# Issuing the odd-numbered weight chunks of the expert stage from ScalarE's queue

**Trace summary.** One profiled execution on the slowest core, in us unless ns is written; L12 is line 12 of the kernel. 1 busy time (PEld: TensorE's weight loads), 2 busy tenths in 40 slices (PEclk: granted clock), 3 DMA queues, 4 the chain that ended last, 5 costly groups with the idle time before them and its releaser, 6 DMA issues. The chain is left out here.

```text
span 3539.0 us, 34401 instructions
## 1 busy us (share of the span) xinstructions
PE 3196.0 (90%) x11192; PEld 1424.6 (40%) x11192; DVE 1861.4 (53%) x4137; ACT 1112.9 (31%) x2999; POOL 877.7 (25%) x796
## 2 busy tenths in 40 slices
PE   8999999999999997989899879998888988877776
PEld 7565343434334433443344323343334444422222
DVE  7743112111221127676776777668764487667664
ACT  1241111110110114444444544445333124434333
POOL 0000000000000003444444444445440024444442
PEclk9999999999999999999999999999999999999999
DMA  9737999999999999999999999999997169999998
GB/s 406 323 144 296 426 427 426 422 419 425 410 428 428 399 427 394 413 421 421 414 416 417 419 421 411 407 421 411 421 403 296 68 278 402 421 421 416 411 419 333
DMA packets 155585, 1370.05 MB, mean 387 GB/s; under 512 B 18335, under 2 KB 18847, under 8 KB 23950
## 3 DMA queue, kind: packets, MB, share of 16 engines
q0 software_dynamic: 111360, 805.46, 55.2%
q1 hardware_dynamic: 44046, 562.36, 38.0%
HBM read 1366.60 MB, written 1.15 MB: 386 GB/s over the span
## 5 line engine op out<-in xcount | busy, mean ns | idle before, releaser
L3103 PE MATMUL ps<-sb_arena,sb_diag 128*128 128x512 f32 x3072 | 1487.6, 623 | 285.6 <-ACT sb_diag L3078 284.5
L1884 POOL DMA_INDIRECT sb_arena<-in_uv,sb_idx x768 | 865.0, 1126 | 2302.1 <-PE ps L3103 1067.2
L3033 DVE SCALAR_TENSOR_TENSOR sb_arena<-sb_arena,sb_H 128x1024 f32<-128x1024 f32 x768 | 941.2, 1226 | 583.6 <-DMA sb_arena<-in_uv,sb_idx 389.0
L3103 PEld LDWEIGHTS ps<-sb_arena,sb_diag 128*128 128x128 f32 x3072 | 562.1, 195 | 1161.4 <-ACT sb_diag L3078 610.1
L1545 PE MATMUL ps<-sb_ring,sb_arena 128*64 128x512 f32 x3072 | 674.4, 594 | 3.6 <-DMA sb_ring<-in_moe 3.6
L3069 ACT ACTIVATE sb_act<-sb_dots 128x1 f32<-128x1 f32 x768 | 154.8, 202 | 1023.3 <-DVE sb_arena L3033 1019.6
L1545 PEld LDWEIGHTS ps<-sb_ring,sb_arena 128*64 128x64 f32 x3072 | 214.3, 137 | 441.7 <-issue 430.0
L1746 DVE TENSOR_SCALAR sb_arena<-ps 128x512 f32<-128x512 f32 x32 | 22.1, 692 | 593.0 <-PE ps L1545 577.4
L3078 ACT ACTIVATE sb_diag<-sb_consts,sb_act 128x128 f32<-128x128 f32 x768 | 308.5, 402 | 28.6 <-PE ps L3103 3.5
L3073 ACT ACTIVATE sb_act<-sb_act,sb_wts 128x1 f32<-128x1 f32 x768 | 226.2, 295 | 25.1
L183 PE MATMUL ps<-sb_ring,sb_arena 128*128 128x512 f32 x416 | 182.0, 594 | 1.9 <-DVE sb_arena L832 1.3
(11 more groups left out here) (364 smaller groups left out, 2504.4 us busy)
## 6 DMA issues: line engine op xcount, KB each, us to landing
sb_ring<-in_moe SPq DMA_DIRECT2D x192, 2048.0 KB, 16.4
sb_ring<-in_w_mod SPq DMA_DIRECT2D x24, 2048.0 KB, 14.5
sb_ring<-in_w_in SPq DMA_DIRECT2D x10, 2048.0 KB, 15.7
sb_ring<-in_a_w_in SPq DMA_DIRECT2D x8, 2048.0 KB, 13.6
sb_ring<-in_b_w_in SPq DMA_DIRECT2D x8, 2048.0 KB, 13.0
sb_ring<-in_w_q SPq DMA_DIRECT2D x6, 2048.0 KB, 13.3
sb_arena<-in_uv,sb_idx POOLq DMA_INDIRECT x768, 14.8
sb_ring<-in_a_w_out SPq DMA_DIRECT2D x4, 2048.0 KB, 12.8
```

The lines of the kernel that those rows point to most:

```text
L1884: pool.indirect_dma_start(row_buffer(m, n), None, d[f"uv{layer}"], bass.IndirectOffsetOnAxis(m.idx[:, pair % 2, k:k + 1], 0))\
L3033: nc.vector.scalar_tensor_tensor(out=u, in0=u, scalar=1.0, in1=m.H[:, order[i], :], op0=ALU.mult, op1=ALU.mult, accum_out=m.dots[:, n_ % P ...
L3103: last = nc.tensor.matmul(out[h], m.diag[n_ % DIAGS], uv[b][:, D + h * 512:D + (h + 1) * 512], start=opens, stop=ends)
```

**Old kernel.**

| | us |
|---|---|
| median of 3 runs (lowest to highest) | 3541.35 (3540.29 to 3546.61) |
| the profiled execution's own time | 3540.89 |
| its span in the trace | 3539.0 |
| TensorE busy | 3196.0 (90%) |
| VectorE busy | 1861.4 (53%) |
| ScalarE busy | 1112.9 (31%) |
| GpSimd busy | 877.7 (25%) |

**Computes.**

```python
def moe_ffn(y, router_w, router_b, w_gate, b_gate, w_up, b_up, w_down, b_down):
    ...                       # route each token to its top 4 of 32 experts
    def expert_block(args):
        xb, e = args
        gt = xb @ w_gate[e] + b_gate[e]
        up = xb @ w_up[e] + b_up[e]
        gt = jnp.minimum(gt, SWIGLU_LIMIT)
        up = jnp.clip(up, -SWIGLU_LIMIT, SWIGLU_LIMIT)
        hdn = gt * jax.nn.sigmoid(SWIGLU_ALPHA * gt) * (up + 1.0)
        return hdn @ w_down[e] + b_down[e]
    ...                       # weigh by the gates and add up per token
```

**Change tried.**

`Ring.load` is split so that one chunk is issued by `send`, on whichever engine is given. In the expert stage SyncE issues the even-numbered chunks only (`load_even`), while ScalarE issues the odd-numbered ones, from the first chunk of expert 1 on, at three points of its own program in each expert: after the sigmoid, after the copy of `hT`, and after the copy of `ye`. At each point it issues those odd chunks whose slots have been used by what it has already waited for. Every chunk still has its slot, its wait and its semaphore.

```diff
     def load(self, sp, end):
         for n in range(self.sent, min(end, len(self.chunks))):
-            _, src, size, slot = self.chunks[n]
-            if self.nth[n]:
-                sp.wait_ge(self.marks(f"chunk_used{slot}"), self.nth[n])
-            sp.dma_start(self.mem[:, slot, 0:size], src).then_inc(self.marks(f"chunk_in{slot}"), 16)
+            self.send(sp, n)
         self.sent = max(self.sent, min(end, len(self.chunks)))
+
+    def send(self, eng, n):
+        _, src, size, slot = self.chunks[n]
+        if self.nth[n]:
+            eng.wait_ge(self.marks(f"chunk_used{slot}"), self.nth[n])
+        eng.dma_start(self.mem[:, slot, 0:size], src).then_inc(self.marks(f"chunk_in{slot}"), 16)
+
+    def load_even(self, sp, end):
+        for n in range(self.sent, end):
+            if n % 2 == 0:
+                self.send(sp, n)
+        self.sent = max(self.sent, end)
...
+    begun = ring.at["moe0.0"] + PER_EXPERT
...
             for e in range(NE):
-                ring.load(sp, ring.at[f"moe{e}.{PER_EXPERT - 1}"] + 1)
+                ring.load_even(sp, ring.at[f"moe{e}.{PER_EXPERT - 1}"] + 1)
                 context.sync(sp, e)
...
+            odd_sent = begun
+
+            def send_odd(e, c):
+                nonlocal odd_sent
+                n = ring.at[f"moe{e}.{c}"]
+                end = min(last, n + (NSLOT if e < FIVE_FROM - 1 else NSLOT - 1) + 1)
+                for i in range(odd_sent, end):
+                    if i % 2:
+                        ring.send(act, i)
+                odd_sent = max(odd_sent, end)
+
             def expert(p, e):
                     act.wait_ge(M(name("g_ready", p)), at(p, e, 1))
                     nc.scalar.activation(x.sig, x.g, ACT.Sigmoid, scale=SW_ALPHA).then_inc(M(name("sig_ready", p)), 1)
+                    if p == 0:
+                        send_odd(e, 1)
...
                     nc.scalar.activation(x.hT.rearrange("p a b c -> p (a b c)"), m.ps[:, 6, :], ACT.Copy).then_inc(M(name("hT_ready", p)), 1)
+                    if p == 0:
+                        send_odd(e, 3)
...
                     nc.scalar.activation(x.ye, m.ps[:, 6, :], ACT.Copy).then_inc(M(name("ye_ready", p)), 1)
+                    if p == 0:
+                        send_odd(e, 5)
```

**Forecast.** TensorE and the DMA engines were both taken as full in the expert stage, so the change relieves neither and adds delay. 3541 minus 1 plus 4 gave 3544 us, range 3534 to 3562, with 0.60 for no change.

**Effect.** New time over old: 1.0115, so slower.

| | before | after |
|---|---|---|
| median, us (lowest to highest) | 3542.76 (3540.29 to 3546.61) | 3583.79 (3578.56 to 3588.94) |
| the profiled execution's own time, us | 3540.89 | 3582.14 |
| its span in the trace, us | 3539.0 | 3580.3 |

Both medians are of four executions. The kernel became slower: the ratio is 1.0115, 95% interval 1.0099 to 1.0131, some 41 us.

What follows compares the result with a forecast made beforehand.

Steps and rivals of the forecast that it cites:

- What bounds the stage: Expert stage: TensorE and DMA engines both full; removing every wait for a chunk would bring only 3.6 us.
- The 1 us that the forecast took off as a gain: The minus 1 in the sum 3541 minus 1 plus 4, within the 3.6 us of TensorE's chunk waits.
- One fewer still leaves the DMA engines full: Expert stage: median landing 16.2 us, some three chunks in flight at 5.0 us each; one fewer keeps the engines full.
- 2 to 6 us of new waits for everything: Allowance for TensorE's new waits, from less held in the ring and chunks landing in pairs, mostly after expert 25.
- Two queues may let chunks land in pairs instead of in order: I allow 2 to 6 us.: Expert stage: two queues may upset landing order; with a less full ring, 2 to 6 us of new waits.
- The slower outcome: Late issues and queue sharing land chunks after their turn, about 0.8 us in each of 32 experts: 3565 us, chance 0.30.
- The lag itself: Odd chunks wait for ScalarE's next point: 1 to 4 us where parity suits, 4 to 8 us in some third of experts.
- ScalarE's issues cost ScalarE nothing that matters: Expert stage: ScalarE's own extra issues fall in its idle time.

**Why the prediction was wrong.**

The forecast was 3544 us, no change, with 3534 to 3562 us as range; the kernel took 3583.79 us against 3542.76 us. The main cause of the measured outcome: in the expert stage both TensorE and the DMA engines are full, with almost nothing in hand, and the change delays the chunks that TensorE needs next, so that its waits for them grew from 3.6 to 35.4 us and the stage became 44 us longer (421 GB/s fell to 405). It does so in two ways. Odd chunks are issued late, after ScalarE's next point. And with a second queue an odd and an even chunk are moved side by side, each at about half speed, so that the even one often lands first, while TensorE waits for the odd one.

This is shown by taking the two apart. "Late" means that the odd chunk is issued only at ScalarE's point, on time that it is issued when its slot has been used:

| | time against before (95% interval) | TensorE's waits for expert chunks, us | of these, with the next chunk already landed | chunks landed ahead of the one before, of 194 | at most one chunk under way, us |
|---|---|---|---|---|---|
| the kernel before | | 3.6 | 0 | 0 | 31 |
| late issues alone, one queue | +0.43% (0.28 to 0.58) | 14.3 | 0 | 0 | 56 |
| second queue alone, GpSimd's | +0.50% (0.33 to 0.66) | 15.4 | 6.1 | 7 | 38 |
| both, on GpSimd's queue | +1.42% (1.22 to 1.61) | 38.8 | 38.8 | 68 | 90 |
| the change itself | +1.15% (0.99 to 1.31) | 35.4 | 29.9 | 57 | 74 |

On GpSimd's queue both together cost more than the sum, 1.42% against 0.93%, though the issues were also somewhat later there (3.3 us in the mean, 2.8 us in the others). For ScalarE's queue, 1.15%, the excess is within the noise. The last two columns are counted from the issues and landings of the chunks between expert 1's first issue and the last landing.

- *What bounds the stage.* The forecast saw rightly that TensorE and the DMA engines are both full (200.00 of 200.00 us; 1.00 of the time). It then read TensorE's 3.6 us of waiting for chunks as the size of the matter, a bound on the gain. That held, but it hid what a loss costs: the 186 chunks of experts 1 to 31 and the 8 of the context layer, at the 4.9 us that lie between landings in the trace before, are 951 us of transfer for a stretch of 963 us, and the row loads come on top. The DMA engines have hardly any time in hand over the whole of it, and the trace before has chunks that land with 0.0 us to spare, at experts 3, 22, 23 and 31. The 1 us that the forecast took off as a gain stands there without a reason.
- *"One fewer still leaves the DMA engines full"*, said of the chunks in flight. This step failed: the late issues by themselves cost 15.5 us, and the forecast had 2 to 6 us of new waits for everything. It went by a median landing of 16.2 us, some three chunks under way. But just behind the context chunks the ring is full and nothing is under way: there chunks land in 7.6 us, the shortest of the stage, and a late issue becomes time without a transfer, 10.9 us in all against 1.5 us. With one chunk under way the engines weren't full either, 76% busy in the trace before, while with three or more they were. With the late issues alone the stretch of 500 to 600 us fell from 426 to 398 GB/s, with TensorE still busy in all of it; the bill came later, in 14.3 us of waits.
- *"Two queues may let chunks land in pairs instead of in order: I allow 2 to 6 us."* The mechanism was named, its size was wrong: the second queue alone cost 17.0 us, and 31.8 us of waits came instead of 2 to 6. The slower outcome that the forecast gave a chance of 0.30 named both causes too, at 0.8 us for each expert and 3565 us in all, just outside the stated range; it was 1.4 us for each of 31 experts. New waits were expected mostly after expert 25; the two queues from expert 26 on alone cost 10.6 us, but in the change itself experts 26 to 31 have 12.7 of the 35.4 us of waits, and the rest came before. The Trainium skill, "DMA: Bandwidth & Descriptors", section "Queues, rings and completion order", says that each DMA engine goes round the queues that have work, packet by packet. The trace agrees: from 1003 to 1011 us the two queues had 51.5% and 49.6% of the engines, while TensorE used up what it had and then waited for the chunk of one of them. The same page of the Trainium skill, section "Rules for kernel authors", says that spreading transfers over issuing engines brings no bandwidth; here it came to 405 instead of 421 GB/s.
- *A stream was missed.* Five row loads of 0.5 MB share SyncE's queue in expert 2. In one queue they delayed all alike; with two they delayed the even chunks alone, 24.7 us to landing against 13.1 us for odd ones, and made the longest wait, 9.9 us. Starting the two queues behind them removed that wait; what it won in time is not clear, 3581.19 us (1.0104 with interval 1.0087 to 1.0121) against 3583.79 us, and 28.8 us of other waits stayed in the one execution that was traced.
- *The clock was missed.* Six of the 17 waits, of 2.07 to 9.91 us, were followed by matmuls at a lower granted clock (0.72 in the 6 us at a wait of 2.24 us). The same 3072 matmuls were busy for 686.7 us instead of 674.4 us, 12.3 us on top of 31.8 us more of waits, and 9.9 of them are the matmuls right behind these six.
- *The lag itself*, the time from a used slot to ScalarE's issue, was put at 1 to 4 us, and at 4 to 8 us where the parity doesn't suit. That was about right: 0.1 to 2.5 us where the parity suits, 3.5 to 8 us, once 11 us, where not. That ScalarE's issues cost ScalarE nothing that matters held too: the loss was there in full when GpSimd issued.

Not tried: a second hardware queue fed on time. The queue alone was measured on GpSimd's software queue, with semaphores of its own, so how much of its 17.0 us is owed to two queues, and how much to that queue's own ways, stays open; 5.6 of its 15.4 us of waits stand behind the row loads. Leaving out the branch code to make room for them cost nothing (0.9997, 0.9987 to 1.0007).

**What to carry to other kernels.**

Where a stream of loads runs at the DMA engines' rate, one queue in the order of use is worth keeping: here a second added no rate and gave up the order, and it did most harm when its issues hung on another engine's program. Before judging a delay by the median time to landing, look at the shortest one: there nothing else is under way, and a delay leaves the DMA engines idle. And a small wait before is no measure of slack; add up the bytes of the stage against its length.

**What the runs showed of the hardware.**

Two queues with work got equal shares, 51.5% and 49.6%, whichever was urgent. Fed on time, queues of SyncE and GpSimd kept the chunks nearly in order (7 of 194 landed ahead of the one before).

A single 2 MB transfer did not fill the DMA engines. With one chunk under way they were busy for 76% of the time before the change and 73% after, with three or more for 99% or all of it (counted from the DMA packets of the expert stage). Such a chunk took 7.6 us to land, while in a full queue one landed every 4.9 us.

How long a wait is does not by itself say whether the clock falls. After waits of 2.07, 2.24 and 2.25 us the 16 matmuls took 5.35 us; after one of 2.17 us in the same kernel, and after 2.76 and 3.17 us where the two queues start at expert 4, they took 3.65 us. The reason isn't shown. This one, in the kernel after, came after a wait of 0.92 us and kept the full rate as well:

```profile
1070.10 3.65 PE L1557 MATMUL ps<-sb_ring,sb_arena 128*64 128x512 f32 x16 [0.92 <-DMA sb_ring<-in_moe]
```
